# An opening array for the first transfers, and the split of the weight blocks moved in order: a hybrid attention and expert layer on eight cores

## The chip, the cores and the metric

The kernel runs on all 8 cores of one Trainium2 chip (two dies, cores 0 to 3 and 4 to 7). Every core computes 64 of the 512 tokens. The metric is the device time of the slowest core in microseconds: 374.0 us is the median of three runs (372.35 to 374.02).

## The reference, cut to what matters

```python
n = rms_norm(h, mix_norm)
proj = n @ w_in                     # qf, kf, vf, f_logit, qd, kd, vd
o_f = forgetting_attention(qf, kf, vf, cumsum(log_sigmoid(f_logit + b_f)))
o_d = differential_attention(qd, kd, vd, rel_bias_table)
h = h + concat(o_f, o_d) @ w_out
h = h + peer(rms_norm(h, peer_norm))     # product keys, 8 heads, 16 experts each, gathered rows
h = h + sigmoid(rms_norm(h, ple_norm) @ w_gate) * (p @ ple_w_proj)
```

Everything is float32, with D = 1024 and 512 tokens. Each core needs keys and values of all 512 tokens, and queries, experts and the rest of its own 64 only.

## The kernel before

Five engine programs are written out by hand, each with its own order of instructions, and meet through semaphores. SyncE (SP) issues every plain transfer, in program order, and each of its waits holds back all issues behind it.

**Split products.** The projection of keys and values is a float32 product made of three products at the fast rate: high part of the tokens by high part of the weights, low by high, and high by low. `nT_hi` and `nT_lo` hold the two parts of the turned tokens in 8 chunks of 128 channels, `w_hi` and `w_lo` the parts of the weights in a ring of 5 slots of 128x1024. A part `hi` is a copy by ScalarE (`high_part`, L1006; `first_high`, L1011, for the halves of block 0; `token_high`, L1017, which also multiplies by the norm's gain). The part `lo` is the difference: by VectorE for the tokens and for blocks 0 to 3 (`token_low`, L1257; `first_low`, L1283; `low_part`, L1277), by GpSimd for blocks 4 to 15 (L519 for block 4, in two halves, and `low_part`, L512).

**Weight blocks.** Blocks 0 to 3 are the values of the forgetting heads, 4 to 11 the eight key pairs, 12 to 15 the values of the differential heads. They come through the raw ring `w_raw` of 3 slots: `load_block` (L399) waits until the block that had the slot before is split.

**TensorE's order.** 12 products of zeros (`zero_products`, L571) run while the first transfers are under way. Then `value_chunk` (L580) runs over the 8 chunks, with 12 products of 128x512 in each (the first needs chunk 0 of the tokens and the first half of block 0), and `forget_chunk` (L608) behind each. Then come 12 units of 24 products (L643 to L651): 8 key units, one for each of blocks 4 to 11, and 4 value units that all read blocks 12 to 15, two chunks a block. `between` puts the small steps behind chunks of units: `turn_means` (L618) behind chunk 1 of the first key unit, `key_means(0)` (L671 to L676) behind chunk 5 of the second, `queries` (L659, 32 products) behind its last chunk, `turn_queries` (L764) behind chunk 4 of the third, and the scores, transposes and value products of the pairs after that. A key unit does not start before its whole block is split.

**The loop over the keys.** For each n from 0 to 8, ScalarE squares the keys of unit n (L1083), splits the raw blocks of `BLOCKS_BESIDE[n]`, and does the inverse root (`key_inverse(n)`, L1089 and L1091) and the softmax of older pairs. GpSimd takes the low part of the squares (L531) and then of the same blocks. At n = 0 ScalarE also waits for the cumulative sum of the forget gates (VectorE's scan, L1362) before `key_inverse(0)`. At n = 1 it splits block 8, and then does `query_squares` (L1063); VectorE sums them (L1374 to L1382), ScalarE takes the inverse root (L1068, L1070), VectorE scales the queries (L1387), and only then can TensorE turn them.

**The last part.** The output projection, query products and the choice of experts (TensorE and VectorE, to about 157 us) are followed by 64 gathers of 128 rows of 8 KB (L553) with the products on them, and by the gate. The time after the first gather is spent moving 67 MB.

## Time and profile before

| | us |
|---|---|
| median of three runs | 374.0 |
| the profiled execution | 374.51 |
| its span on the slowest core (core 7) | 372.0 |
| spans of the other cores | 367.6 to 370.6 |

Over the span of core 7 TensorE is busy 252.2 us (68%), VectorE 212.7 (57%), GpSimd 119.6 (32%), ScalarE 109.1 (29%). In the first 160 us TensorE is busy nearly without a break; after that the transfers run at about 340 GB/s to the end. The page's slices are 9.3 us each; its clock line gives what the throttle granted to TensorE in tenths of full speed (2.4 GHz). The span leaves out what lies around it in the execution: 374.51 - 372.0 = 2.5 us.

### The profile page before, as it was taken

Reading aid. Unit: us, or ns where it says so; the run is one execution under the profiler, and the core shown is the slowest. Engines: PE = TensorE matmul, PEld = TensorE weight load, DVE = VectorE, ACT = ScalarE, POOL = GpSimd, SP = SyncE. Lnnn points to the kernel's source line nnn. Section 1 sums busy time; section 2 is a strip of 40 time slices with the busy share of each in tenths; the row PEclk is TensorE's granted clock in tenths of the full one; section 3 lists DMA queues with packets and bytes.
Section 4 is the critical chain, followed back from the end, with each engine's and each line's share of the span. In section 5 each row is a group of like instructions: output and inputs, shape, how many; then the busy total and the mean of one; then the engine's idle time right before and its main releaser. Section 6 shows DMA issues by size and latency. Waiting matters only on the chain.

```text
span 372.0 us, 4919 instructions; the slowest of 8 cores (367.6 to 372.0 us)
## 1 busy us (share of the span) xinstructions
PE 252.2 (68%) x1834; PEld 139.3 (37%) x1834; DVE 212.7 (57%) x547; ACT 109.1 (29%) x240; POOL 119.6 (32%) x103
## 2 busy tenths in 40 slices
PE   5999999999999999788555286305344333333555
PEld 3788756777766775344211021000001000000222
DVE  0653797774567602460899974597454454444452
ACT  2564364474685301200322211120015000000023
POOL 4003264443661000143346165315333533340000
PEclk9699999999999999989655555555555555555899
DMA  6999784977107599999999999999999999999960
GB/s 94 329 335 327 266 231 135 307 269 277 56 2 270 194 278 341 322 308 290 329 336 343 344 343 344 336 347 338 321 335 336 349 344 344 338 347 340 314 228 28
DMA packets 19990, 105.21 MB, mean 283 GB/s; under 512 B 2752, under 2 KB 3816, under 8 KB 11264
## 3 DMA queue, kind: packets, MB, share of 16 engines
q0 software_dynamic: 9360, 67.11, 53.0%
q1 hardware_dynamic: 10608, 37.80, 31.3%
q8 instruction: 14, 0.23, 0.3%
q14 instruction: 8, 0.07, 0.1%
HBM read 104.64 MB, written 0.27 MB: 282 GB/s over the span
## 4 chain that ended last, share of the span: by engine, by line
DMA 39%; PE 25%; issue 15%; DVE 12%; POOL 6%; ACT 1%; SPq 1%; DVEq 0%; POOLq 0%
DMA turned_ring<-in_experts,idx 23%; DMA query_ring<-in_experts,idx 12%; PE banks L580 7%; PE banks L822 5%; DMA w_raw<-in_w_blocks 4%; POOL w_lo L512 4%; PE banks L987 2%; PE banks L649 2%; PE banks L651 2%; PE banks L650 2%; DVE turned_ring L1712 1%; POOL k_lo L531 1%; DVE first_ring L1712 1%; PE banks L608 1%; DVE spread L1722 1%
## 5 line engine op out<-in xcount | busy, mean ns | idle before, releaser
L553 POOL DMA_INDIRECT first_ring<-in_experts,idx x30 | 33.8, 1126 | 92.7 <-PE banks L987 47.2
L987 PE MATMUL banks<-first_ring,spread 128*32 128x256 f32 x240 | 31.1, 610 | 46.2 <-DVE spread L1722 46.1
L1712 DVE CUSTOM_DVE_ANT_0 first_ring<-x_dup,first_ring 128x1024 f32<-128x1024 f32 x30 | 36.7, 1225 | 27.5 <-DMA first_ring<-in_experts,idx 27.5
L1203 ACT ACTIVATE act_z<-z 128x1 f32<-128x1 f32 x64 | 12.9, 203 | 127.8 <-DVE z L1712 125.5
L987 PE MATMUL banks<-turned_ring,spread 128*32 128x256 f32 x192 | 24.2, 593 | 28.0 <-DVE spread L1722 27.2
L1712 DVE CUSTOM_DVE_ANT_0 turned_ring<-x_dup,turned_ring 128x1024 f32<-128x1024 f32 x24 | 29.3, 1221 | 22.1 <-DMA turned_ring<-in_experts,idx 22.1
L553 POOL DMA_INDIRECT turned_ring<-in_experts,idx x23 | 26.5, 1150 | 33.6 <-PE banks L987 22.0
L987 PEld LDWEIGHTS banks<-first_ring,spread 128*32 128x32 f32 x240 | 5.9, 137 | 69.9 <-DVE spread L1722 69.2
L512 POOL TENSOR_TENSOR w_lo<-w_raw,w_hi 128x1024 fp32r<-128x1024 f32 x11 | 26.6, 2428 | 8.3 <-ACT w_hi L1006 8.3
L987 PE MATMUL banks<-query_ring,spread 128*32 128x256 f32 x80 | 10.8, 634 | 25.2 <-DVE spread L1722 25.2
L643 PE MATMUL banks<-nT_hi,w_hi 128*128 128x512 f32 x64 | 26.5, 415 | 0.0
L644 PE MATMUL banks<-nT_lo,w_hi 128*128 128x512 f32 x64 | 25.1, 392 | 0.0
L645 PE MATMUL banks<-nT_hi,w_lo 128*128 128x512 f32 x64 | 25.1, 391 | 0.0
L987 PEld LDWEIGHTS banks<-turned_ring,spread 128*32 128x32 f32 x192 | 4.8, 135 | 47.0 <-DVE spread L1722 42.0
L1722 DVE TENSOR_SCALAR spread<-con,act_z,g_all 128x32 f32<-128x32 f32 x64 | 19.0, 297 | 2.9 <-ACT act_z L1203 2.1
L531 POOL TENSOR_TENSOR k_lo<-k_sq,k_hi 128x512 fp32r<-128x512 f32 x8 | 10.8, 1344 | 30.9 <-ACT k_hi L1083 30.9
L1712 DVE CUSTOM_DVE_ANT_0 query_ring<-x_dup,query_ring 128x1024 f32<-128x1024 f32 x10 | 12.2, 1223 | 12.8 <-DMA query_ring<-in_experts,idx 12.8
L1006 ACT CAST w_hi<-w_raw 128x1024 fp32r<-128x1024 f32 x15 | 15.5, 1045 | 7.5 <-DMA w_raw<-in_w_blocks 7.5
L553 POOL DMA_INDIRECT query_ring<-in_experts,idx x10 | 11.0, 1099 | 19.9 <-PE banks L987 19.0
L987 PEld LDWEIGHTS banks<-query_ring,spread 128*32 128x32 f32 x80 | 2.0, 140 | 34.0 <-DVE spread L1722 34.0
L643 PEld LDWEIGHTS banks<-nT_hi,w_hi 128*128 128x128 f32 x64 | 12.0, 188 | 5.3 <-issue 2.8
L1272 DVE TENSOR_SCALAR v_sb<-banks,small 128x512 f32<-128x512 f32 (+1 forms) x9 | 5.8, 688 | 14.0 <-PE banks L651 11.0
(243 smaller groups left out, 525.5 us busy)
## 6 DMA issues: line engine op xcount, KB each, us to landing
w_raw<-in_w_blocks SPq DMA_DIRECT2D x15, 512.0 KB, 8.0
wq_sb<-in_w_q SPq DMA_DIRECT2D x4, 1024.0 KB, 12.6
w_o<-in_w_out SPq DMA_DIRECT2D x4, 1024.0 KB, 11.3
w_query<-in_w_query SPq DMA_DIRECT2D x2, 2048.0 KB, 9.5
w_query_late<-in_w_query SPq DMA_DIRECT2D x2, 2048.0 KB, 13.9
x_sb<-in_x SPq DMA_DIRECT2D x4, 512.0 KB, 11.9
x_raw<-in_x_t SPq DMA_DIRECT2D x3, 512.0 KB, 9.8
w_g_first<-in_w_gate SPq DMA_DIRECT2D x1, 1536.0 KB, 9.6
```

Source lines behind the costliest of these rows:

```text
L512: nc.gpsimd.tensor_tensor(w_lo[:, s, :], w_raw[:, b % RAW_RING, :], w_hi[:, s, :].bitcast(F32), ALU.subtract).then_inc(lo_made, 1)
L531: nc.gpsimd.tensor_tensor(k_lo[:], k_sq[:], k_hi[:].bitcast(F32), ALU.subtract).then_inc(k_low, 1)
L553: nc.gpsimd.indirect_dma_start(out=gathered_rows(j, 0, 2 * D), out_offset=None, in_=experts, in_offset=bass.IndirectOffsetOnAxis(ap=idx[:, ...
L580: return nc.tensor.matmul(banks[:, VF_BANKS[i], :], tokens[:, c, i * P:(i + 1) * P], weight, start=first, stop=last)
L643: nc.tensor.matmul(own, hi, nT_hi[:, c, :], start=first, stop=False)
L644: nc.tensor.matmul(own, hi, nT_lo[:, c, :], start=False, stop=False)
L645: t = nc.tensor.matmul(own, lo, nT_hi[:, c, :], start=False, stop=last)
L822: t = nc.tensor.matmul(banks[quarter(r), bank, at_col:at_col + width], stationary(c), weight(c, r), start=(c == first), stop=(c == last))
L987: t = nc.tensor.matmul(banks[quarter(r), Y_BANKS[j // GROUP_PICKS], 0:QUARTER_D], spread[:, j % 2, :], gathered_rows(j, D + r * QUARTER_D, ...
L1006: nc.scalar.copy(w_hi[:, slot(b), :], w_raw[:, b % RAW_RING, :]).then_inc(hi_made, 1)
L1712: nc.vector.tensor_tensor_reduce(out=rows_in, in0=x_dup[j // GROUP_PICKS][:], in1=rows_in, scale=1.0, scalar=0.0, op0=ALU.mult, op1=ALU.ad ...
L1722: nc.vector.tensor_scalar(spread[:, j % 2, :], ident4, act_z[:, j:j + 1], g_all[:, j:j + 1], ALU.mult, ALU.mult).then_inc(spread_ready, 1)
```

## The change

**Opening.** A new input array `opening` holds, for each of the 128 partitions, the 8 gains of the norm, then chunk 0 of the tokens, the first half of block 0, chunk 1 and the second half. Two transfers bring it: 4,128 and 4,096 bytes a partition. They replace five: the gains (32 bytes a partition) and four of 2,048 bytes. `first_parts` and `mix_gain` are views of it; it lies where `v_sb` is written later. Block 0 thus no longer uses the raw ring, and the load of block 3 waits for nothing. TensorE runs 16 products of zeros in place of 12. The product `n_own` (L1302) is made in two parts.

**Order of the loads.** Blocks 4 and 5 are loaded ahead of and directly behind the token rows `x_sb`; the small arrays come after them. Before, block 4 came after all of these and block 5 after the first half of the query weights.

**Order of the splits.** ScalarE takes the high part of block 4 before the squares of the token rows (L1038), and of block 5 before it waits for the turned means. GpSimd takes the low part of block 5 before it waits for the small arrays. In the loop over the keys each later block moves: n = 0 has block 6 alone, behind `key_inverse(0)`; n = 1 has block 7, behind `query_squares`; n = 2 to 4 have 8 to 10; n = 5 has 11 and 12; n = 6 has 13 and 14; n = 7 has 15.

The diff, without its context lines where these say nothing:

```diff
@@ -78,7 +78,8 @@
-ZERO_PRODUCTS = 12
+ZERO_PRODUCTS = 16
+OPENING = 2
@@ -90,7 +91,7 @@
-def layer(nc, x_t, x, x_own, consts, own_masks, rows8, cols, peer_rows, lambdas, b_f, bucket_hot, rel_table,
+def layer(nc, opening, x_t, x, x_own, consts, own_masks, rows8, cols, peer_rows, lambdas, b_f, bucket_hot, rel_table,
...
@@ -182,6 +182,10 @@
+        opened = sb_at("opened", [P, CHUNKS + 2 * OPENING * SEQ], v_at, p_at + 256)
+        mix_gain = opened[:, 0:CHUNKS]
+        first_parts = opened[:, CHUNKS:].rearrange("p (k a n) -> p k a n", k=OPENING, a=2)
@@ -201,7 +205,8 @@
-        x_raw = sb("x_raw", [P, CHUNKS, SEQ])
+        x_raw = sb("x_raw", [P, CHUNKS - OPENING, SEQ])
+        at[0] = wide_at + CHUNKS * SEQ * 4
@@ -260,9 +265,9 @@
-        con_in, gain_in, wf_in = sem("con_in"), sem("gain_in"), sem("wf_in")
-        xt_in = [sem(f"xt_in{k}") for k in range(5)]
-        half_in = [sem(f"half_in{k}") for k in range(2)]
+        con_in, wf_in = sem("con_in"), sem("wf_in")
+        opening_in = [sem(f"opening_in{k}") for k in range(OPENING)]
+        xt_in = [sem(f"xt_in{k}") for k in range((CHUNKS - OPENING) // 2)]
@@ -322,7 +327,7 @@
-        BLOCKS_BESIDE = {0: (6, 7), 1: (8,), 2: (9,), 3: (10,), 4: (11,), 5: (12, 13), 6: (14, 15)}
+        BLOCKS_BESIDE = {0: (6,), 1: (7,), 2: (8,), 3: (9,), 4: (10,), 5: (11, 12), 6: (13, 14), 7: (15,)}
...
@@ -394,12 +403,12 @@
-                    if b >= RAW_RING:
+                    if b > RAW_RING:
-                    sp.dma_start(w_raw[:, b % RAW_RING, :], w_blocks[b]).then_inc(raw_in[b % RAW_RING], 16)
-                def load_turned(k, first, last):
-                    sp.dma_start(x_raw[:, first:last, :], x_t[:, first:last, :]).then_inc(xt_in[k], 16)
+                    sp.dma_start(w_raw[:, b % RAW_RING, :], w_blocks[b - 1]).then_inc(raw_in[b % RAW_RING], 16)
+                def load_turned(k):
+                    sp.dma_start(x_raw[:, 2 * k:2 * k + 2, :], x_t[:, 2 * k:2 * k + 2, :]).then_inc(xt_in[k], 16)
@@ -409,36 +418,31 @@
-                sp.dma_start(col[:, MIX_G:], cols[:, MIX_G:]).then_inc(gain_in, 16)
-                for k in range(2):
-                    load_turned(k, k, k + 1)
-                    sp.dma_start(w_raw[:, 0, k * 512:(k + 1) * 512],
-                                 w_blocks[0][:, k * 512:(k + 1) * 512]).then_inc(half_in[k], 16)
+                for k in range(OPENING):
+                    s = slice(CHUNKS + k * D if k else 0, CHUNKS + (k + 1) * D)
+                    sp.dma_start(opened[:, s], opening[:, s]).then_inc(opening_in[k], 16)
-                load_turned(2, 2, 4)
-                load_block(1)
-                load_turned(3, 4, 6)
-                load_block(2)
-                load_turned(4, 6, 8)
-                load_block(3)
+                for k in range((CHUNKS - OPENING) // 2):
+                    load_turned(k)
+                    load_block(k + 1)
+                load_block(K_BLOCK)
+                for i in range(TILES):
+                    sp.dma_start(x_sb[:, i, :], x[i * P:(i + 1) * P, :]).then_inc(x_wo_in[i], 16)
+                sp.dma_start(col[:], cols).then_inc(small_in, 16)
+                load_block(K_BLOCK + 1)
                 sp.dma_start(hot[:], bucket_hot).then_inc(small_in, 16)
-                for i in range(TILES):
-                    sp.dma_start(x_sb[:, i, :], x[i * P:(i + 1) * P, :]).then_inc(x_wo_in[i], 16)
-                sp.dma_start(col[:, 0:MIX_G], cols[:, 0:MIX_G]).then_inc(small_in, 16)
                 sp.wait_ge(filled, 4)
-                load_block(K_BLOCK)
                 sp.wait_ge(n_lo, CHUNKS)
-                sp.wait_ge(n_own_ready, 1)
+                sp.wait_ge(n_own_ready, 2)
                     load_query_weights(k)
-                load_block(K_BLOCK + 1)
                 sp.wait_ge(x_sq, TILES)
                     load_query_weights(k)
@@ -521,10 +525,10 @@
+                low_part(K_BLOCK + 1)
                 pool.wait_ge(small_in, 16 * SMALL_LOADS)
-                low_part(K_BLOCK + 1)
...
@@ -1006,16 +1010,17 @@
-                    act.wait_ge(half_in[k], 16)
+                    act.wait_ge(opening_in[k], 16)
-                    nc.scalar.copy(w_hi[:, slot(0), s], w_raw[:, 0, s]).then_inc(hi_made, 1)
+                    nc.scalar.copy(w_hi[:, slot(0), s], first_parts[:, k, 1, :]).then_inc(hi_made, 1)
-                    act.wait_ge(xt_in[c if c < 2 else c // 2 + 1], 16)
-                    if c == 0:
-                        act.wait_ge(gain_in, 16)
-                    nc.scalar.activation(nT_hi[:, c, :], x_raw[:, c, :], ACT.Copy,
-                                         scale=col[:, MIX_G + c:MIX_G + c + 1]).then_inc(n_hi, 1)
+                    if c < OPENING:
+                        act.wait_ge(opening_in[c], 16)
+                    else:
+                        act.wait_ge(xt_in[c // 2 - 1], 16)
+                    nc.scalar.activation(nT_hi[:, c, :], tokens_of(c), ACT.Copy,
+                                         scale=mix_gain[:, c:c + 1]).then_inc(n_hi, 1)
@@ -1033,6 +1038,7 @@
                 token_high(7)
+                high_part(K_BLOCK)
@@ -1041,14 +1047,14 @@
                 nc.scalar.activation(rstd, ln_ms, ACT.Exp, scale=-0.5).then_inc(x_ri, 1)
-                high_part(K_BLOCK)
+                high_part(K_BLOCK + 1)
                 act.wait_ge(mean_rows, 1)
-                high_part(K_BLOCK + 1)
                 act.wait_ge(f_step, 2)
+                act.wait_ge(small_in, 16 * SMALL_LOADS)
@@ -1126,8 +1132,11 @@
                 for n in range(2 * PAIRS + 1):
                         key_squares(n)
-                    for b in BLOCKS_BESIDE.get(n, ()):
-                        high_part(b)
+                    if n == 1:
+                        query_squares()
+                    if n:
+                        for b in BLOCKS_BESIDE.get(n, ()):
+                            high_part(b)
@@ -1135,10 +1144,12 @@
                         own_forget_copies()
-                        query_squares()
                         query_inverse()
                         key_inverse(n)
+                    if n == 0:
+                        for b in BLOCKS_BESIDE[n]:
+                            high_part(b)
@@ -1254,8 +1265,8 @@
-                    nc.vector.scalar_tensor_tensor(out=nT_lo[:, c, :], in0=x_raw[:, c, :],
-                                                   scalar=col[:, MIX_G + c:MIX_G + c + 1],
+                    nc.vector.scalar_tensor_tensor(out=nT_lo[:, c, :], in0=tokens_of(c),
+                                                   scalar=mix_gain[:, c:c + 1],
@@ -1280,8 +1291,8 @@
-                    nc.vector.tensor_tensor(w_lo[:, slot(0), s], w_raw[:, 0, s], w_hi[:, slot(0), s].bitcast(F32),
-                                            ALU.subtract).then_inc(dve_lo_made, 1)
+                    nc.vector.tensor_tensor(w_lo[:, slot(0), s], first_parts[:, k, 1, :],
+                                            w_hi[:, slot(0), s].bitcast(F32), ALU.subtract).then_inc(dve_lo_made, 1)
@@ -1299,9 +1310,11 @@
-                nc.vector.tensor_tensor(n_own[:], x_raw[:, :, SEQ - 1:OWN_AT - 1:-1],
-                                        col[:, MIX_G:].unsqueeze(2).to_broadcast([P, CHUNKS, OWN]),
-                                        ALU.mult).then_inc(n_own_ready, 1)
+                for own, of in ((slice(0, OPENING), first_parts[:, :, 0, SEQ - 1:OWN_AT - 1:-1]),
+                                (slice(OPENING, CHUNKS), x_raw[:, :, SEQ - 1:OWN_AT - 1:-1])):
+                    nc.vector.tensor_tensor(n_own[:, own, :], of,
+                                            mix_gain[:, own].unsqueeze(2).to_broadcast(
+                                                [P, own.stop - own.start, OWN]), ALU.mult).then_inc(n_own_ready, 1)
...
@@ -1843,14 +1856,13 @@
-                               + [np.zeros((P, 3), np.float32), by_chunks(peer_norm), by_chunks(ple_norm),
-                                  first(mix_norm).reshape(CHUNKS, P).T], axis=1),
+                               + [np.zeros((P, 3), np.float32), by_chunks(peer_norm), by_chunks(ple_norm)], axis=1),
-        "w_blocks": np.concatenate([value_blocks(vf), key_blocks(kf), key_blocks(kd), value_blocks(vd)]),
+        "w_blocks": np.concatenate([value_blocks(vf)[1:], key_blocks(kf), key_blocks(kd), value_blocks(vd)]),
@@ -1864,12 +1876,18 @@
+    mix_columns, first_block = first(mix_norm).reshape(CHUNKS, P).T, value_blocks(vf)[0]
-        arrays = dict(shared, x=rolled, x_t=rolled.T.reshape(CHUNKS, P, SEQ).transpose(1, 0, 2), x_own=by_quarters(tokens[own][::-1]),
+        turned = rolled.T.reshape(CHUNKS, P, SEQ).transpose(1, 0, 2)
+        opening = [mix_columns]
+        for k in range(OPENING):
+            opening += [turned[:, k], first_block[:, k * 512:(k + 1) * 512]]
+        arrays = dict(shared, opening=np.concatenate(opening, axis=1), x=rolled, x_t=turned[:, OPENING:],
+                      x_own=by_quarters(tokens[own][::-1]),
```

## Rows read from the trace of the kernel before

**Rows 1.** The profile's slices of core 7, TensorE's busy tenths and its clock:
```profile
PE   5999999999999999788555286305344333333555
PEclk9699999999999999989655555555555555555899
```

**Rows 2.** Spans and mean granted clocks of the cores, four of eight:
```profile
core 1: 370.3 us, clock 0.760
core 2: 370.5 us, clock 0.751
...
core 5: 367.9 us, clock 0.759
...
core 7: 372.0 us, clock 0.761
```

**Rows 3.** Timeline, start and us first: first gather of core 7, then of core 5.
```profile
156.61 1.11 POOL L553 DMA_INDIRECT first_ring<-in_experts,idx  x1 [41.68 <-DVE idx L1660]
...
152.32 1.11 POOL L553 DMA_INDIRECT first_ring<-in_experts,idx  x1 [41.63 <-DVE idx L1660]
```

**Rows 4.** Timeline of TensorE, the 32 query products: core 7, then core 5.
```profile
52.24 7.09 PE L659 MATMUL banks<-wq_sb,n_own 128*64 128x512 f32 x32
...
47.99 7.09 PE L659 MATMUL banks<-wq_sb,n_own 128*64 128x512 f32 x32
```

**Rows 5.** Timeline of TensorE on core 7, opening; idle time before and releaser in brackets:
```profile
1.31 4.81 PE L571 MATMUL banks<-c_rows 128*128 128x512 f32 x12 [1.31 <-POOL c_rows L495]
9.97 2.04 PE L580 MATMUL banks<-w_hi,nT_hi 128*128 128x512 f32 x4 [3.85 <-ACT w_hi L1011]
...
15.23 1.17 PE L580 MATMUL banks<-w_hi,nT_hi 128*128 128x512 f32 x4
```

**Rows 6.** The same opening on cores 5 (two rows), 2 and 4:
```profile
7.60 1.16 PE L580 MATMUL banks<-w_hi,nT_hi 128*128 128x512 f32 x4 [0.79 <-ACT w_hi L1011]
...
10.41 1.07 PE L580 MATMUL banks<-w_hi,nT_hi 128*128 128x512 f32 x4
...
8.99 1.61 PE L580 MATMUL banks<-w_hi,nT_hi 128*128 128x512 f32 x4 [2.46 <-ACT w_hi L1011]
...
8.44 1.16 PE L580 MATMUL banks<-w_hi,nT_hi 128*128 128x512 f32 x4 [1.64 <-ACT w_hi L1011]
```

**Rows 7.** Timeline of ScalarE on core 7, its first two pieces of work:
```profile
8.08 0.72 ACT L1017 ACTIVATE nT_hi<-x_raw,col 128x512 fp32r<-128x512 f32 x1 [6.06 <-DMA x_raw<-in_x_t]
...
9.21 0.62 ACT L1011 CAST w_hi<-w_raw 128x512 fp32r<-128x512 f32 x1 [0.41 <-DMA w_raw<-in_w_blocks]
```

**Rows 8.** TensorE's waits for GpSimd: core 1 (two rows), core 7 (one):
```profile
34.57 0.47 PE L643 MATMUL banks<-nT_hi,w_hi 128*128 128x512 f32 x1 [0.94 <-POOL w_lo L519]
43.15 0.47 PE L643 MATMUL banks<-nT_hi,w_hi 128*128 128x512 f32 x1 [1.22 <-POOL w_lo L512]
...
50.20 0.50 PE L675 MATMUL banks<-k_hi,mean_hi 128*128 128x512 f32 x1 [0.40 <-POOL k_lo L531]
```

**Rows 9.** Timeline of core 7: the chain of the queries, ScalarE, VectorE twice, TensorE:
```profile
59.37 0.60 ACT L1063 ACTIVATE q_sq<-banks 128x512 f32<-128x512 f32 x1 [0.43 <-PE banks L659]
...
61.43 0.17 DVE L1379 TENSOR_SCALAR q_ms<-q_ms 64x16 f32<-64x16 f32 x1
...
62.41 0.69 DVE L1387 TENSOR_TENSOR q_tok<-banks,q_ms 128x512 f32<-128x512 f32 x1 [0.25 <-ACT q_ms L1070]
...
63.99 0.60 PE L764 MATMUL banks<-con,q_tok 128*128 128x128 f32 x4
```

**Rows 10.** Timeline of core 4 at the same place, GpSimd and VectorE:
```profile
58.44 2.39 POOL L512 TENSOR_TENSOR w_lo<-w_raw,w_hi 128x1024 fp32r<-128x1024 f32 x1
...
60.34 0.52 DVE L1379 TENSOR_SCALAR q_ms<-q_ms 64x16 f32<-64x16 f32 x1
```

**Rows 11.** Core 7: GpSimd's last key squares, and TensorE's first product with block 15:
```profile
113.64 1.29 POOL L531 TENSOR_TENSOR k_lo<-k_sq,k_hi 128x512 fp32r<-128x512 f32 x1 [1.98 <-ACT k_hi L1083]
...
118.14 0.39 PE L649 MATMUL banks<-w_hi,nT_hi 128*128 128x512 f32 x1
```

More of the change, by code:

```diff
@@ L749, in queries @@
                 def queries():
-                    pe.wait_ge(n_own_ready, 1)
+                    pe.wait_ge(n_own_ready, 2)
                     pe.wait_ge(rel_out, 1)
```

7 lines of the change are left out of this document (4 added, 3 removed).

## The prediction

> **What bounds the kernel now.** I read the profile's slices first, then the spans of the cores, then the timeline of single engines at three places: the opening, the end of the key phase and the first gather. The slices [rows 1] show TensorE at nine tenths or more in slices 1 to 15, that is to about 150 us, and half empty later; its clock line shows one bad place in that stretch, slice 1 (9.3 to 18.6 us) at 0.6. So up to the first gather every microsecond in which TensorE starts late, runs at half clock or waits is a microsecond of the end, and hardly anything else is. Behind the first gather the transfers fill the time, and that part does not depend on when it starts: on core 7 from 156.61 to the end at 372.0 are 215.4 us, on core 5 from 152.32 to 367.9 are 215.6 us [rows 2, 3]. From the query products to the first gather it is equally rigid: 156.61 - 52.24 = 104.37 us and 152.32 - 47.99 = 104.33 us [rows 3, 4]. The cores thus differ by what happens in their first 52 us. Core 7, the slowest, started its first real product at 9.97, core 5 at 7.60 [rows 5, 6], and core 7 was the later by 4.25 us at the queries.
>
> Three losses stand there. First, the start itself: TensorE sat idle 3.85 us between the zeros and the first product on core 7. Second, the clock: the first 12 products of core 7 took 15.23 - 9.97 = 5.26 us, those of core 5 10.41 - 7.60 = 2.81 us, the same work. In the timeline core 7's products run at 1.2 GHz there; the idle time before was 3.85 us, on core 2 it was 2.46 us and the first four products were already slow (1.61 us), on core 4 it was 1.64 us and they were not (1.16 us) [rows 5, 6]. Third, waits for GpSimd: the core that starts early runs into the splits. Core 1 waited 0.94 us for block 4 and 1.22 us for block 5; core 7, late anyway, waited only 0.40 us for key squares [rows 8].
>
> **The change, part by part**, worked out for core 7, against its own span of 372.0 us.
>
> *The opening transfers.* Before, TensorE needed two landings for chunk 0: tokens (ScalarE begins at 8.08) and half of block 0 (9.21) [rows 7]; the product came 9.97 - 9.21 = 0.76 us behind the second. Now there is one landing, and both copies follow it: 0.63 us from the first copy to the second (0.72 long, overlapping) and then the same 0.76, some 1.4 us. The landing is not in the trace. Its bounds are the two landings there: as late as 9.2, since the bytes are the same (start 10.6, a loss of 0.6 us), or, since it is issued first and with packets twice as large, as early as 7.5 (start 8.9, a gain of 1.1 us). Five issues become two and the small array of gains is gone; the old half of block 0 was third in the queue, and it took two more 0.4 us issues to reach it. I take a landing at 7.9 and a start at 9.3: **-0.65 us**. The nearer row is the first landing, as that too was nearly the first in the queue.
>
> *Four more zeros.* At the full rate (2.81 us / 12 = 0.23 us) they take 0.9 us and shift the end of the zeros from 6.12 to 7.0. With a start at 9.3 the idle time falls from 3.85 to 2.3 us, between the 1.64 that kept the clock and the 2.46 that did not. I take it that the clock holds for nearly all of the first chunk: 5.26 - 2.81 = **-2.45 us**; the other bound is 0. On core 5 the zeros could end just when the data are there, which costs a fast core some tenths and the end nothing.
>
> *Inputs of the later chunks.* Core 7 would be at chunk 2 at about 15.4 in place of 18.5. Blocks 1 to 3 and the tokens come through the same queue as before, with fewer issues ahead of them, and the load of block 3 no longer waits for a split. Cost 0; if the second piece of the opening is late, up to 1 us on a core.
>
> *Blocks 4 and 5 earlier.* This takes away the wait of core 7 for key squares (VectorE's forget chain ran beside GpSimd's split of block 5, and ScalarE's squares stood behind that chain): **-0.40 us**. On core 1 it takes away 0.94 + 1.22 = 2.16 us. Without it core 7, now 3 us earlier, would have met these waits itself. The cover is the load order: the token rows land behind one more block of 512 KB, about 1.5 us at 340 GB/s. Their squares feed the turned means, which TensorE needs behind the second chunk of the first key unit, some 5 us after the squares are done today. SP now also waits for the split of block 1 before it issues the token rows; enough is in flight for that wait of some 3 us. What is queued behind are the small arrays and the query weights, needed 8 us or more after they land.
>
> *Block 6 behind the first key inverse.* ScalarE's copy comes after the forget sum and `key_inverse(0)`. The unit that needs block 6 starts behind the queries, 7.1 us after 52.24 [rows 4]; the copy and GpSimd's 2.4 us fit in, since GpSimd no longer holds up the scan before it. Cost 0, up to 1.
>
> *Block 7 behind the query squares.* This is the part that speaks against the change. Before, GpSimd split block 8 from 59.02 to 61.42, and VectorE's L1379 came at 61.43; ScalarE's inverse and L1387 at 62.41 to 63.10 followed, and TensorE turned the queries at 63.99, with 0.9 us to spare [rows 9]. Now ScalarE copies block 7 behind the squares: 59.37 + 0.5 + 1.05 = 60.9, GpSimd runs from 61.0 to 63.4, and L1379 finds it running. Core 4 shows what that does: GpSimd ran from 58.44 to 60.83, L1379 came at 60.34 and took 0.52 in place of 0.17 us, ending as GpSimd did [rows 9, 10]. So L1379 would end at 63.5, 2.0 us later, and the queries come 2.0 - 0.9 = 1.1 us too late for TensorE: **+1.15 us** on every core. The bounds are 0 (VectorE is first, or the slack grows) and 2.0.
>
> The Trainium skill, "SBUF — State Buffer", section "Who interferes with whom", says of GpSimd and such a VectorE instruction that "Whoever issues first gets the shared pair for the whole instruction". The trace agrees with its 0.52 us, though it shows only the last part of such a hold. By that rule this part costs its 1.1 us; if engines shared the port in slices instead, it would cost next to nothing.
>
> *The last blocks.* Block 15 is now split at n = 7, behind the key squares that GpSimd ends at 114.9: 117.3 at best, and TensorE wants it at 118.14 [rows 11]. 0.8 us of slack, less up to 0.5 if VectorE is in the way. Cost 0, up to 0.5. Blocks 8 to 14 keep 2.5 us or more, as their distance to the unit that uses them was a whole unit of 8 us more. One more piece of `n_own` costs VectorE 0.2 us in idle time.
>
> *Sum.* -0.65 - 2.45 - 0.40 + 1.15 = -2.35 us: core 7 ends at 369.65. The others must be looked at too, since they may end last then. Core 1 cannot start before 7.5 because of the zeros: 370.3 - 2.16 + 1.15 = 369.3. Core 2: -0.6 for its start, some -1.6 for its clock, +1.15: 369.45. So all three lie within 0.4 us, and the slowest is at 369.65. The profiled execution of 374.51 becomes 372.15; it was 0.5 above the median, so the forecast is 374.0 - 2.35, about **371.6 us**.
>
> **The rivals.**
>
> *The clock still falls.* The idle time of 2.3 us is close to the 2.46 of core 2. If the slowest core loses most of the 2.45 us again, -0.65 - 0.40 + 1.15 and perhaps 0.4 of the clock saved: 373.7 us.
>
> *The opening lands early on all cores.* Some cores had their first tokens at 4 us. Then no core starts later than the zeros allow, 7.5 to 7.8, core 7 is no longer the last, and core 1's 369.3 sets the end: -2.7, 371.3 us. The Trainium skill, "DMA: Bandwidth & Descriptors", section "Anatomy of one DMA", fits a transfer with a fixed 2.0 us and bytes over 436 GB/s; for 528 KB that is an estimate of 3.2 us, a landing at about 4 us. Core 7's first 256 KB, in at 8.08 after an issue at 1.19, disagree with that.
>
> *No price for block 7.* If VectorE gets through, 1.15 us less: 370.4 us.
>
> *The piece is too big (the slower side).* The first piece is 528 KB, and nothing can start on half of it. Before, four pieces shared the engines and the first half megabyte counted as landed only at 9.2, when about 0.8 MB had been moved; if the last packets of piece 0 come as late as those of the fourth transfer did, about 10.8, the start is 12.2, the clock is down all the same, and the sum is +2.2 - 0.4 + 1.15 = +2.95: 377.0 us. It is worse than before from a landing of 9.3 on with the clock down. Against it speaks that the earlier transfers of a queue did land first.
>
> *It does not do what it says.* The splits could be early, yet the loads late: if SP's wait for block 1's split starves the queue, token rows land 3 us later, the turned means hold TensorE for some 1.5 us and the sum is -0.9: 373.1 us.
>
> **How the numbers follow.** Forecast 0.40, at 371.6 and between 370.6 and 372.6; clock 0.20 (373.7); early opening 0.14 (371.3); no price 0.08 (370.4); too big 0.10 (377.0); late loads 0.08 (373.1). The range of 370.2 to 374.3 takes in all but the fifth and the edges of the others. About 0.5% (1.9 us, 372.1 to 375.9) is what a measurement of this kernel can tell from no change. Faster by more: 0.33 of the forecast's 0.40, 0.13, 0.08 and a little of the others, 0.56. Slower by more: most of the fifth case, and mishaps on top of the second: 0.11. Within: 0.33.
>
> **What would show it.** In the profile after: one landing ahead of ScalarE's two copies at 7.5 to 8.3 on core 7; its first product at 9 to 9.7; 12 products in 2.8 us and a clock line without a 6 in slice 1; no wait of TensorE for L512 or L519 in the first 50 us; L1379 at 2 us in place of 0.17, and a wait of TensorE before L764 of about 1.1 us, so that from the queries to the first gather it is 105.5 us in place of 104.4. The part behind the first gather should stay at 214 to 216.5 us; if that moves by 2 us, the whole argument from TensorE's start fails. A core that is last for another reason than its start would also prove it wrong.

## The result and the profile after

| | us |
|---|---|
| changed kernel, median of 10 runs | 386.91 (386.27 to 388.06) |
| kernel before, median of 10 runs | 374.27 (372.35 to 389.35) |
| ratio | 1.0355 [1.0328, 1.0382] |
| profiled execution of the changed kernel, and its span | 387.57, 385.6 (core 6) |

It is slower by 3.6%, where I had forecast 371.6 us, faster. In some executions of either kernel one or more pairs of cores run at a lower clock, as shown below, and the ratios from here on are of executions without such a pair, except this 1.0355, as the changed kernel had no other here. The spans and the mean clocks of the eight cores in the profiled execution say where to look:

```profile
core 0: 384.5 us, clock 0.690
core 1: 385.0 us, clock 0.695
core 2: 366.7 us, clock 0.753
core 3: 366.6 us, clock 0.755
core 4: 366.9 us, clock 0.755
core 5: 368.8 us, clock 0.752
core 6: 385.6 us, clock 0.692
core 7: 383.2 us, clock 0.694
```

Two kinds of cores run the same program. Four end at 366.6 to 368.8 us, below the 369.65 that my sum gave for the slowest; four end at 383.2 to 385.6 with a clock lower by 0.06. They come as pairs, (0,1) and (6,7), one on each die. The slices of core 6 show the clock at 0.9 in slice 1 and at 0.8 from slice 2 to slice 17 (counted from 0), where core 7 before had one 6 and then nines [rows 1]:

```profile
PE   8999999999999999999657186324344333333755
PEclk9988888888888888889755555555555555555599
```

The next stretches are of core 0 around the fall, of core 6 at the other end, and of core 4 for comparison. The columns kept here are the stretch, its length, TensorE's busy time and instructions, the granted clock, the DMA share and GB/s; those of the other engines are left out.

```profile
11.00:12.00 1.00, 1.00 (x6) 1.00 1.05 270
12.00:13.00 1.00, 1.00 (x6) 0.84 0.95 291
13.00:14.00 1.00, 1.00 (x6) 0.81 1.00 287
```

```profile
165.00:170.00 5.00, 4.52 (x68) 0.81 0.91 286
170.00:175.00 5.00, 5.00 (x82) 0.85 0.59 199
175.00:180.00 5.00, 4.05 (x61) 1.00 1.01 320
```

```profile
30.00:40.00 10.00, 10.00 (x49) 1.00 0.99 308
80.00:120.00 40.00, 39.00 (x207) 1.00 0.44 154
```

TensorE is busy throughout at 0.81 of full speed, which is neither of the clock's two levels (1.2 and 2.4 GHz), from 12 us on cores 0 and 1, from 14 us on cores 6 and 7, until 173 to 175 us, some 4 us behind the first gather. I call such a pair held. The four other cores stay at 1.00 up to their first gathers and are at 0.81 only for 5 to 7 us, from 162 to 164 us on. All 13 recorded executions of the changed kernel here had at least one held pair (36 of 52 pairs); of the kernel before, by their times, 2 of 10 had (389.35 and 386.49 us). The two cores of a pair were always held together.

What a held pair costs can be read off two rows of core 4 and two of core 6, the query products and the first gather (core 4 first, then core 6):

```profile
45.95 7.09 PE L663 MATMUL banks<-wq_sb,n_own 128*64 128x512 f32 x32
...
151.38 1.11 POOL L557 DMA_INDIRECT first_ring<-in_experts,idx  x1 [38.87 <-DVE idx L1673]
```

```profile
52.03 8.63 PE L663 MATMUL banks<-wq_sb,n_own 128*64 128x512 f32 x32
...
169.62 1.11 POOL L557 DMA_INDIRECT first_ring<-in_experts,idx  x1 [44.03 <-DVE idx L1673]
```

The same 32 products take 8.63 us in place of 7.09. Up to the queries core 6 loses 52.03 - 45.95 = 6.1 us (0.4 of it because its first product came later, 7.60 against 7.23), from there to the first gather 117.6 - 105.4 = 12.2 us: 18.3 of the 18.7 us between the two spans. Behind the first gather it is 216.0 us on core 6 and 215.5 on core 4, about the 215.4 to 215.6 of the kernel before.

The Trainium skill, "TensorE: Matmul & The Clock Gate", Part 1, warns of just such a state: a peak-current limiter that takes a whole die to 13/16 of the clock while three or more of its cores run dense matmuls, and holds it there while the load lasts; zeros as data don't start it. The trace agrees in the level (0.81) and the hold. No row shows 0.81 while zeros ran, but the falls at 12 to 14 us came well behind the zeros, so this tests little. It differs in the place (pairs, while the other pair of the die stays at 1.00 to its first gather with the same work) and in that the kernel before, as dense on all cores, escaped it in 8 of 10 executions.

The rest of the profile is what the change itself did. The opening on core 7, ScalarE and then TensorE:

```profile
5.49 0.72 ACT L1022 ACTIVATE nT_hi<-opened 128x512 fp32r<-128x512 f32 x1 [3.47 <-DMA opened<-in_opening]
6.12 0.60 ACT L1015 CAST w_hi<-opened 128x512 fp32r<-128x512 f32 x1
```

```profile
1.31 6.56 PE L575 MATMUL banks<-c_rows 128*128 128x512 f32 x16 [1.31 <-POOL c_rows L499]
7.71 1.07 PE L584 MATMUL banks<-w_hi,nT_hi 128*128 128x512 f32 x4
```

The piece is used from 5.49 us on, in place of 8.08 and 9.21 [rows 7], and the first product follows the zeros at once, at 7.71 in place of 9.97 [rows 5]. ScalarE's second copy had ended at 6.72, so on this core the 16 zeros, and no longer the landing, set the start. On the eight cores ScalarE begins at 4.7 to 6.5 and TensorE at 6.86 to 7.89 us. And on core 4, block 7's split on GpSimd beside the query sums on VectorE, with TensorE's wait (before: [rows 10]):

```profile
54.70 2.38 POOL L516 TENSOR_TENSOR w_lo<-w_raw,w_hi 128x1024 fp32r<-128x1024 f32 x1 [3.25 <-ACT w_hi L1010]
```

```profile
55.15 1.96 DVE L1392 TENSOR_SCALAR q_ms<-q_ms 64x16 f32<-64x16 f32 x1
```

```profile
58.66 0.66 PE L768 MATMUL banks<-con,q_tok 128*128 128x128 f32 x4 [0.79 <-DVE q_tok L1400]
```

GpSimd ends at 57.08 and VectorE's scalar multiply, which came 0.45 us behind the split's start, at 57.11: it ended only with the split, as forecast. It took 1.96 us, where 0.52 stood in [rows 10] and 0.17 in [rows 9].

### The profile page after: what moved, and what is told of

Read it like the earlier page. It is cut to its first block, busy times and chain, and to the rows that moved or that the text cites. A ratio compares the mean times of both kernels' runs of the same rounds, so it can differ in the third digit from the quotient of the medians.

```text
span 385.6 us, 4925 instructions; the slowest of 8 cores (366.6 to 385.6 us)
## 1 busy us (share of the span) xinstructions
PE 272.6 (71%) x1838; PEld 156.1 (40%) x1838; DVE 205.7 (53%) x548; ACT 108.7 (28%) x240; POOL 119.8 (31%) x103
## 4 chain that ended last, share of the span: by engine, by line
PE 47%; DMA 37%; DVE 7%; issue 5%; ACT 2%; SPq 0%; POOL 0%; DVEq 0%; ACTq 0%; POOLq 0%
DMA turned_ring<-in_experts,idx 22%; DMA query_ring<-in_experts,idx 13%; PE banks L826 7%; PE banks L584 5%; PE banks L647 4%; PE banks L649 4%; PE banks L648 4%; DMA w_raw<-in_w_blocks 3%; PE banks L653 2%; PE banks L663 2%; PE banks L654 2%; PE banks L655 2%; PE banks L991 2%; PE banks L729 1%; DVE turned_ring L1725 1%
## 5 line engine op out<-in xcount | busy, mean ns | idle before, releaser
L557 POOL DMA_INDIRECT first_ring<-in_experts,idx x30 | 35.6, 1186 | 92.5 <-PE banks L991 44.4
L991 PE MATMUL banks<-first_ring,spread 128*32 128x256 f32 x240 | 32.0, 626 | 45.2 <-DVE spread L1735 45.1
L557 POOL DMA_INDIRECT turned_ring<-in_experts,idx x23 | 23.6, 1026 | 31.9 <-PE banks L991 22.7
L647 PE MATMUL banks<-nT_hi,w_hi 128*128 128x512 f32 x64 | 29.3, 457 | 0.0
L991 PE MATMUL banks<-query_ring,spread 128*32 128x256 f32 x80 | 10.8, 634 | 25.4 <-DVE spread L1735 25.4
L649 PE MATMUL banks<-nT_hi,w_lo 128*128 128x512 f32 x64 | 27.7, 433 | 0.0
L648 PE MATMUL banks<-nT_lo,w_hi 128*128 128x512 f32 x64 | 27.7, 433 | 0.0
L1725 DVE CUSTOM_DVE_ANT_0 query_ring<-x_dup,query_ring 128x1024 f32<-128x1024 f32 x10 | 12.2, 1224 | 13.3 <-DMA query_ring<-in_experts,idx 13.3
L557 POOL DMA_INDIRECT query_ring<-in_experts,idx x10 | 12.5, 1246 | 21.7 <-PE banks L991 20.8
L647 PEld LDWEIGHTS banks<-nT_hi,w_hi 128*128 128x128 f32 x64 | 13.9, 218 | 5.6 <-issue 3.3
L649 PEld LDWEIGHTS banks<-nT_hi,w_lo 128*128 128x128 f32 x64 | 14.0, 218 | 2.8
## 6 DMA issues: line engine op xcount, KB each, us to landing
w_query<-in_w_query SPq DMA_DIRECT2D x2, 2048.0 KB, 11.5
```

Of the source, the lines that this page charges most:

```text
L557: nc.gpsimd.indirect_dma_start(out=gathered_rows(j, 0, 2 * D), out_offset=None, in_=experts, in_offset=bass.IndirectOffsetOnAxis(ap=idx[:, ...
L647: nc.tensor.matmul(own, hi, nT_hi[:, c, :], start=first, stop=False)
L648: nc.tensor.matmul(own, hi, nT_lo[:, c, :], start=False, stop=False)
L649: t = nc.tensor.matmul(own, lo, nT_hi[:, c, :], start=False, stop=last)
L991: t = nc.tensor.matmul(banks[quarter(r), Y_BANKS[j // GROUP_PICKS], 0:QUARTER_D], spread[:, j % 2, :], gathered_rows(j, D + r * QUARTER_D, ...
L1725: nc.vector.tensor_tensor_reduce(out=rows_in, in0=x_dup[j // GROUP_PICKS][:], in1=rows_in, scale=1.0, scalar=0.0, op0=ALU.mult, op1=ALU.ad ...
```

## The experiments

Three chips carried them: 7, 3 and 4. The one of the measurement above has no number here and may be one of these or a fourth. Each group has its own runs of the kernel before. Held executions are counted apart; a median in us is of all executions, where nothing else is said.

**Group 1, chip 7.** The first suspects are the zeros, the order of the splits, and that nothing lies between zeros and products.

`e1`, the changed kernel with the old number of zeros:
```diff
-ZERO_PRODUCTS = 16
+ZERO_PRODUCTS = 12
```


> The changed kernel with 12 products of zeros in place of 16, all else as changed. In the changed kernel six cores of eight went from the zeros to the real products without idle time, the granted clock fell to 0.81 on cores 0, 1, 6 and 7 at 12 to 14 us and stayed there to 170 us, and those cores ended at 383 to 386 us against 366.6 to 368.8 us. Theory 1 (no pause): the clock falls where the zeros run straight into products at the full rate. The zeros would end 0.9 us earlier here while the data land at 4.8 to 6.5 us (products possible at 6.2 to 7.9 us), so some cores get a pause of up to 1.3 us and fewer pairs fall: if none, about 370 us, else 385 us still. Theory 2 (order of splits and loads, the removed waits of TensorE): no difference, 386 us. Theory 3 (four more zeros alone): 370 us in all executions.

Measured: 374.96 us, 0.9936 [0.9906, 0.9967], none of 10 held.

`e2`, the kernel before with 16 zeros:


> The kernel before with 16 products of zeros in place of 12. Theory 1 (no pause): the cores that start at 7.4 to 7.6 us (1, 3, 5) would lose their pause, those that start at 8.2 to 10 keep one of 0.5 to 2.9 us; so the clock falls to 0.81 on some pairs in some executions, 386 us then, and 373 us otherwise. Theory 2 (order): no fall beyond what the kernel before has, 372 to 374 us. Theory 3 (zeros alone): 0.81 in all executions, 388 us.

Measured: 376.83 us, 0.9991 [0.9959, 1.0022], none of 10 held.

`e3`, the kernel before with the load order, the split order and `BLOCKS_BESIDE` of the change, without opening and zeros:


> The kernel before with the new order of loads and splits alone: no opening array, 12 products of zeros. Theory 1 (no pause): the pauses of 0.8 to 3.9 us stay, the clock stays at full speed; gain from the waits for blocks 4 and 5 (core 1: 2.2 us, core 7: 0.4 us), loss of about 0.8 us from L1379 behind block 7's low part: 373.5 to 374.5 us. Theory 2 (the denser work of TensorE from 33 us on lets the clock fall): 386 us or more. Theory 3: as theory 1.

Measured: 377.08 us, 0.9994 [0.9968, 1.0021], 1 of 10 held.

`e4`, the changed kernel, its first real product behind the third chunk's high part:
```diff
-                    pe.wait_ge(n_hi, c + 1)
+                    pe.wait_ge(n_hi, c + 1 if c else 3)
```


> The changed kernel, 16 zeros, but TensorE's first real product waits until three chunks of the tokens have their high part (9.5 to 11.3 us in the changed kernel) in place of one. That makes a pause of 2 to 3.5 us between zeros and products on every core. Theory 1 (no pause): the clock does not fall to 0.81; the first products may run at 1.2 GHz for some us; the start is 2.5 to 4 us later, ending at 371 to 375 us. Theory 2 (order) and theory 3 (16 zeros): 0.81 all the same, 388 to 390 us.

Measured: 378.85 us, 1.005 [1.0026, 1.0075], none of 10 held; the products start at 9.8 to 11.5 us.

This chip does something else with every kernel: the slices of core 0 in `e1` and in `e4` show short dips to 0.81 (before took 377.08 us here), and of 31 executions of the kernel before none was held.

```profile
PEclk9988998999999999998555555555555555555799
```

```profile
PEclk9898998899999999969655555555555555555799
```

So the group says next to nothing of the long hold. But it was the first sign that the measured loss doesn't belong to the program alone: with 12 zeros the changed kernel is faster than before by 0.6% here.

**Group 2, chip 3**, with the changed kernel itself as control.

`e5`, the changed kernel unaltered:


> The changed kernel as it is, on the chip of this group, as the control: the chip of the first four experiments let the clock dip to 0.81 for some 15 us at a time in every kernel (the one before at 377.1 us), which the chip of the prediction did not. Theory 1 (no pause between zeros and products): 0.81 held from about 14 us to the first gather on some or all pairs of cores, 384 to 389 us. Theory 4 (it is that one chip's own behaviour): no held fall here, about 374 us.

Measured: 371.65 us (370.17 to 386.68), 0.9909 [0.9881, 0.9937]; 2 of 6 held, where the kernel before had 5 of 15.

`e6`, with 12 zeros:


> The changed kernel with 12 zeros, beside the control. Theory 1: pauses of 0.3 to 1.6 us on most cores as in the first such run, no held fall, 371 to 375 us. Theory 2 (the order of splits and loads holds TensorE too busy): as the control. Theory 4: as the control.

Measured: 2 of 4 held (386.6 and 387.88), the others 371.69 and 372.01 us: too few for a ratio.

`e7`, with 8 zeros:


> The changed kernel with 8 zeros: they end near 4.8 us, still at 1.2 GHz, so every core has a pause of 1.5 to 3.5 us. Theory 1: no held fall; the first chunk may run at 1.2 GHz, up to 2.5 us: 371 to 376 us. Theory 2: as the control.

Measured: 372.14 us, 0.9923 [0.9897, 0.9949]; 2 of 6 held.

`e8`, the kernel before with 24 zeros:


> The kernel before with 24 zeros: they end at about 8.5 to 9.5 us, so all but the latest cores go without a pause from zeros into products, with no opening array and the old orders. Theory 1: 0.81 held on several pairs in most executions, 386 to 391 us. Theory 2 (orders) and theory 5 (the opening array with its earlier real products): no held fall, 373 to 376 us.

Measured: 373.59 us, 0.9965 [0.9937, 0.9993]; 1 of 10 held.

On this chip the changed kernel is faster than before: its four executions without a held pair have a median of 371.3 us against 374.4, a gain of 3.1 us where 2.35 was forecast. The number of zeros matters neither for the time of the changed kernel (medians of those executions of 371.3, 371.9 and 371.7 us with 16, 12 and 8) nor, in so few executions, visibly for the holds.

**Group 3, chip 4.**

`e9`, the changed kernel unaltered:


> The changed kernel itself, as the control of this group, to see on which chip the long fall of the granted clock (0.81 on pairs of cores from about 12 us to about 170 us) comes. Theory 'the change causes it' (the products start at 6.9 to 7.9 us behind 16 zeros without a pause): at least half of the executions have a pair of cores held at 0.81 and end at 386 us or more, and clearly more of them than of the kernel before in the same group. Theory 'the chip decides, and chance': the share of executions with a held pair is that of the kernel before in the same group, and the others take 371 to 372 us (ratio 0.990 to 0.994).

Measured: 370.76 us, 0.9889 [0.9846, 0.9932]; 2 of 7 held. The kernel before: 11 of 23.

`e10`, GpSimd makes block 7's low part behind VectorE's query sums:
```diff
+                    if n == 1:
+                        pool.wait_ge(q_step, 2)
                     for b in BLOCKS_BESIDE.get(n, ()):
                         low_part(b)
```


> After with one wait more: GpSimd makes the low part of block 7 only when VectorE has done the query means (L1395). It prices the one loss of my sum that is the change's own, the scalar multiply of L1392 that took 1.96 us beside GpSimd's 2.39 us instead of 0.52 us, and TensorE's wait of 0.79 us at L768. Theory 'the shared port costs what the wait shows': L1392 takes about 0.5 us again, the wait at L768 goes, undisturbed executions end 0.7 to 1.2 us before those of the control. Theory 'it is hidden anyway': same time as the control within 0.3 us. On the held pairs it should change nothing.

Measured: undisturbed executions 370.1, 368.3, 370.0, 0.9854 [0.9787, 0.9921]; 5 of 8 held, hence a median of 385.84.

`e11`, the opening alone, with the orders of loads and splits of before:
```diff
-                low_part(K_BLOCK + 1)
                 pool.wait_ge(small_in, 16 * SMALL_LOADS)
...
+                low_part(K_BLOCK + 1)
                 for n in range(2 * PAIRS):
```
and the same for `load_block`, `high_part` and `BLOCKS_BESIDE`.


> After with the load and split orders of before put back, so the opening array (with 16 zeros) alone. Theory 'the early, even start behind the zeros brings the held clock': as many executions with a held pair as the control. Theory 'the later splits bring it': as few as before. Undisturbed time by my sum: the start gains (opening and zeros about 3.1 us) without the block terms (0.40 of gain, 1.15 of loss): 370.5 to 371.5 us, about 0.7 us under the control.

Measured: 0.9971 [0.9927, 1.0015], undisturbed about 373.7 us; 9 of 14 held. The undisturbed time missed my 370.5 to 371.5. TensorE's waits for GpSimd, on core 1 and then on core 4 (two), say why:

```profile
34.97 0.47 PE L647 MATMUL banks<-nT_hi,w_hi 128*128 128x512 f32 x1 [2.35 <-POOL w_lo L523]
...
32.60 0.47 PE L647 MATMUL banks<-nT_hi,w_hi 128*128 128x512 f32 x1 [0.38 <-POOL w_lo L523]
41.93 0.47 PE L647 MATMUL banks<-nT_hi,w_hi 128*128 128x512 f32 x1 [1.96 <-POOL w_lo L516]
```

The early start runs into the splits of blocks 4 and 5: seven of the eight cores have one wait of 1.7 to 2.7 us there (core 3 has none over 0.4), some a shorter one too. The profile of the changed kernel has no such wait in its first 50 us.

`e12`, all but the opening (orders and 16 zeros in the kernel before):


> Before with the load and split orders of after and with 16 zeros, so everything but the opening array. Theory 'the opening array brings the held clock': as few executions with a held pair as before. Theory 'zeros and orders together bring it': as many as the control. Undisturbed: 373 to 374.5 us, since the products still wait for separate transfers and their start stays at 8 to 10 us.

Measured: 0.9944 [0.99, 0.9987], undisturbed about 372.6; 7 of 12 held.

**Group 4, chip 4 again.**

`e13`, the changed kernel:


> The changed kernel again as control, beside the kernel before. On two chips the executions with a pair of cores held at 0.81 were 4 of 13 for it and 16 of 38 for the kernel before. Theory 'the chip and chance decide': again about the same share as the kernel before of this group, undisturbed time 370 to 372 us, ratio 0.988 to 0.993. Theory 'on some chips the changed kernel alone trips it, as in the first measurement (13 of 13 against 2 of 10)': nearly all executions at 386 us or more while before mostly stays at 374.

Measured: 4 of 6 held (386.4 to 387.9), the others 369.8 and 370.1 us. The kernel before: 5 of 16 held.

`e14`, the edit of `e10`:


> The wait of GpSimd for VectorE's query means once more, as only 3 undisturbed executions carried its time. If the shared port costs what TensorE's wait at L768 showed (0.79 us), undisturbed executions are 0.6 to 1.2 us below the control of this group and the ratio to the kernel before is 0.984 to 0.990; if e10's 370.0 us was chance, they are level with the control. The share of held pairs is as in the control by every theory but chance.

Measured: 370.06 us, 0.9898 [0.9858, 0.9938]; 3 of 8 held. Core 2 of its profile, VectorE, GpSimd and TensorE:

```profile
55.98 0.17 DVE L1394 TENSOR_SCALAR q_ms<-q_ms 64x16 f32<-64x16 f32 x1
...
56.41 2.39 POOL L516 TENSOR_TENSOR w_lo<-w_raw,w_hi 128x1024 fp32r<-128x1024 f32 x1 [3.63 <-DVE q_ms L1397]
...
58.54 0.60 PE L770 MATMUL banks<-con,q_tok 128*128 128x128 f32 x4
```

The multiply takes 0.17 us, TensorE's wait is gone, and from the queries to the first gather it is 151.16 - 46.78 = 104.4 us on core 2, against 151.93 - 46.49 = 105.4 on the same core in `e9`. The term is 1.06 us in the trace. In the times it is hardly to be seen: over groups 3 to 5 the undisturbed executions have medians of 370.4 us (10 of the changed kernel) and 370.0 us (8 of `e10` and `e14`).

`e15`, the edit of `e4`:


> The pause of 2.7 to 4.4 us between the zeros and the first real product, on a chip that may hold pairs at 0.81 (the chip of e4 held none in any kernel but one execution). Theory 'products straight behind the zeros trip it': far fewer held pairs than in the control. Theory 'dense products of the key section trip it, wherever they start': the same share as in the control. Undisturbed about 3 to 4 us above the control (374 to 375.5 us).

Measured: 375.57 us, 1.0049 [1.0025, 1.0073]; none of 12 held. This is the first kernel on this chip without one. What the pause does on core 1, TensorE's opening and its stretches:

```profile
1.31 6.66 PE L575 MATMUL banks<-c_rows 128*128 128x512 f32 x16 [1.31 <-POOL c_rows L499]
11.85 2.07 PE L584 MATMUL banks<-w_hi,nT_hi 128*128 128x512 f32 x4 [3.88 <-ACT nT_hi L1022]
```

```profile
12.00:13.00 1.00, 1.00 (x3) 0.50 1.04 303
...
16.00:20.00 4.00, 4.00 (x16) 0.82 0.99 328
20.00:30.00 10.00, 10.00 (x45) 1.00 0.87 282
```

On five of the eight cores (1, 3, 5, 6, 7) the clock is at 0.50, that is 1.2 GHz, for all or part of the first products, and goes over to 1.00; on the others the pause is as long as 2.9 us and they start at full clock (four products in 1.19 us). The 0.82 between 16 and 20 us is the mean of 0.50 and 1.00, with the change at about 17.4 us.

**Group 5, chip 4 again.** Both pauses with the edit of `e10`.

`e16`, the changed kernel:


> The changed kernel as control of the two pauses. Every theory expects of it what its chip gives: on the chip of e9 and e13 6 of 13 executions had a held pair, so about half here if that chip comes again; all of them if the first chip does. Undisturbed 370 to 371.5 us.

Measured: 7 of 10 held, hence 386.71 us; the others 369.9 to 371.4, 0.9923 [0.9887, 0.9959]. The kernel before: 5 of 19.

`e17`, short pause (`c + 1 if c else 2`):


> The version of e10 and e14 with the first real product behind the split of the second piece (n_hi 2), so a pause of about 1 to 2 us behind the zeros. Theory 'any pause between zeros and products keeps the pairs from being held': 0 or 1 executions in 8 with a held pair, undisturbed 370.5 to 372 us, and by the median of all executions it would be the fastest of all on a chip that holds pairs. Theory 'only a long pause helps, in which the clock falls to 0.50 and the products start slowly on some cores': the same share as the control.

Measured: 6 of 9 held, hence 387.56 us; the others 370.4 to 370.6, 0.9909 [0.988, 0.9938]. Its profile caught pairs (0,1) and (2,3) held. Core 0, the first product and the fall:

```profile
8.39 1.20 PE L586 MATMUL banks<-w_hi,nT_hi 128*128 128x512 f32 x4 [0.69 <-ACT nT_hi L1024]
```

```profile
12.00:13.00 1.00, 1.00 (x6) 1.00 1.05 315
13.00:14.00 1.00, 1.00 (x5) 0.82 0.96 332
```

The products start 1.0 us later than on core 0 of the changed kernel (7.40), and the clock falls about 1 us later. That the fall follows the start isn't shown by this: on cores 6 and 7 of the changed kernel it fell at 14 us, later than here, with starts at 7.60 and 7.71.

`e18`, long pause:


> The version of e10 and e14 with the pause of e15 (n_hi 3; 2.1 to 3.9 us there). Theory 'the pause keeps the pairs from being held': again none or one execution with a held pair, as in e15 (0 of 12), and undisturbed 374 to 375.5 us. Theory 'e15 was chance': the share of the control.

Measured: 374.81 us, 1.001 [0.9989, 1.0032]; 2 of 12 held, one of them only a part of the time (378.6 us).

The counts on chip 4, executions with a held pair of all that were recorded:

| kernel | held | median of the others, us |
|---|---|---|
| before | 21 of 58 | 374.4 |
| changed (`e9`, `e13`, `e16`) | 13 of 23 | 370.4 |
| changed, block 7 later (`e10`, `e14`) | 8 of 16 | 370.0 |
| the same, short pause (`e17`) | 6 of 9 | 370.5 |
| opening alone (`e11`) | 9 of 14 | 373.7 |
| orders and zeros (`e12`) | 7 of 12 | 372.6 |
| long pause (`e15`, `e18`) | 2 of 24 | 375.2 |

Long pause against the three rows that start straight or nearly so behind the zeros, 2 of 24 against 27 of 48: by chance less than once in a thousand, if executions are independent of each other, which isn't shown. Within its own group the difference stands too: 0 of 12 against 7 of 14 in group 4, 2 of 12 against 13 of 19 in group 5. The changed kernel against before, 13 of 23 against 21 of 58: chance would give such a difference once in seven, so chip 4 alone doesn't show that the change raises the share. The first measurement, 13 of 13 against 2 of 10, speaks for it, but its chip isn't known and it wasn't seen again.

## Why the prediction was wrong, point by point

**The step that failed** is the clock in the sum. I read [rows 1] as one bad place, slice 1, and priced the change on TensorE's clock with that place alone ("I take it that the clock holds for nearly all of the first chunk"), with full clock from there to the first gather. In the measurement the clock at 0.81 cost some 18 us of that stretch on a held core. No term and no rival held it; the slower rival I had named (the piece too big, 377.0) is a different thing and didn't occur: ScalarE had the piece at 5.49 us, not at 10.8. The warning of the Trainium skill named above would have been the rival: by the rule the busy stretch to 157 us runs at 13/16, and the nines of [rows 1] speak against it for one execution only. The three times of the kernel before, 372.35 to 374.02, could easily miss what comes in one execution of three to five.

**What starts the hold** stays open; the runs narrow it. Shown on chip 4: with 2.1 to 4.9 us of idle TensorE ahead of the products, where five of eight cores have the clock at 0.50 in their first products, holds are rare; with 0 to 2.1 us (`e17` has the upper end) they are frequent. That fits the change, whose products begin straight behind the zeros, while in the kernel before the four cores of [rows 5, 6] pause for 0.79 to 3.85 us and two of them start slowly. Not shown: whether the pause, the slow start or merely the later start does it (all go together in `e15` and `e18`), and which part of the change brings it: the opening alone and all but the opening have about the same share. Two runs speak against simple answers. The profile of `e12` has pauses on seven cores, 3.02 and 3.27 us on two of them, and 7 of its 12 executions were held. In that of `e7`, on chip 3, six cores did their first four products at 1.2 GHz (2.04 us) behind 0.75 to 1.79 us of idle time, and 2 of its 6 executions were held, as with its control; so few can't exclude an effect. Also open is why the first measurement held the changed kernel every time; whether a later group ran on its chip can't be told. Chip 3 and chip 4 hold both kernels at times, chip 7 has dips instead.

**The opening** was mis-sized: "a landing at 7.9 and a start at 9.3" was ScalarE at 5.49 and a start at 7.71 on core 7, -2.26 us instead of -0.65. Its rival, the early landing on all cores, is what happened. The estimate with the Trainium skill's "DMA: Bandwidth & Descriptors", "Anatomy of one DMA", a landing at about 4 us, was nearer than my row: ScalarE's first copy came at 4.74 to 6.49. That fit is one of transfers issued by GpSimd, while SyncE issues these, so the nearness proves little.

**Four more zeros**, -2.45 us: the first chunk on core 7 did run at full clock. But not for the sake of the four: with 12 zeros the changed kernel starts as fast and is level (`e6`, two executions without a held pair, 371.69 and 372.01 us, against 371.3), and 16 or 24 of them in the kernel before give 0.1% and 0.35%. The early landing removed the pause and with it the slow start; the sum counted the gain at the wrong part. It also took the zeros for full-rate products (0.9 us for four, an end at 7.0). They aren't at first, though the clock column reads 1.00 there; their durations say otherwise: the 8 zeros of `e7` take 3.78 us, 0.47 each, twice the 0.23 of a product at full clock, and the 16 on core 7 end at 1.31 + 6.56 = 7.87 us. And the bound of 2.46 us for the idle time that loses the clock was too high: core 6 of the kernel before started slowly (four products in 2.04 us) behind 2.35, so a pause of 2.3 us would not have been safe.

**Inputs of the later chunks**, 0: right; only one wait of TensorE over 0.3 us stood there in the profile of the changed kernel, 0.33 on core 6.

**Blocks 4 and 5 earlier**: -0.40 for core 7 was far too small as a price of this part. I had written that core 7, 3 us earlier, would have met these waits itself, and then not counted them. `e11` shows them, 1.7 to 2.7 us each; the undisturbed time is 373.7 without the orders and 370.4 with them. For the sum as a whole it made no difference, as the changed kernel has no such wait. In the kernel before, which starts late, the same orders gave nothing (`e3`, 0.9994). On chip 4 the opening alone is worth 0.7 us (374.4 to 373.7), orders and zeros 1.8 (372.6), and all together 4.0 (370.4). That the two together give more than their sum rests on the waits in the traces: the times alone, of five executions each, don't show it ([0.9927, 1.0015], [0.99, 0.9987] and [0.9846, 0.9932]).

**Block 6 and block 15**, 0: no wait for either showed.

**Block 7 behind the query squares**, +1.15: right, with 1.06 measured. L1379, now L1392, took 1.96 us, and from the queries to the first gather it is 105.44 us against a forecast of 105.5. `e14` removes it by one wait. The rival of no price fell. The rule that the prediction drew from the Trainium skill, "SBUF — State Buffer", "Who interferes with whom", held: the multiply ended 0.03 us behind GpSimd's 2.38 us.

**Behind the first gather**: 214.1 to 216.9 us, also on held cores, against a forecast of 214 to 216.5; only core 5 is above.

So the sum, 369.65 for the slowest span, was one for cores at full clock. Those that were not held ended at 366.6 to 368.8 us, and executions without a held pair gained 3.1 us on chip 3 and 4.0 on chip 4, against 2.35: nearer to the early opening, and partly luck, as the parts missed in both directions. The change was measured with half of the cores and more below full clock.

## What to carry to other kernels

In a kernel like this one, which keeps TensorE busy on all cores for 150 us, the clock of one profiled execution says little of the next: read the clock of every core, and count the executions in which pairs are held, before a forecast is made from one profile. When one edit brings TensorE to a place earlier and another makes the data there ready earlier, price the pair, and ask of each alone what it runs into. GpSimd's split behind VectorE's short steps on the query sums cost nothing that the trace shows; beside them it made one of them take 1.8 us longer (1.96 against 0.17) and cost TensorE 1.06.

A version that beats both in every execution wasn't found: `e14` is the fastest when nothing is held (370.0 us), and the long pause, which rarely is, costs 4.8 us of its own (375.2 against 370.4) and so ends within 0.5% of the kernel before (1.001, 1.0049).

## What the runs showed of the hardware

The third clock value: 0.81 of full speed, on both cores of a pair (0,1), (2,3), (4,5) or (6,7) (one execution of `e18`, held for a part of the time, had its two cores at mean clocks of 0.719 and 0.728), from 12 to 14 us to some 4 us behind the first gather, with the other pair of the same die at 1.00 up to its own first gather. It costs some 16 us: held executions of the changed kernel on chip 4 end at 386.2 to 388.4 us, the others at 369.8 to 371.4. Chips, or occasions, differ in it: every execution of the changed kernel in the first measurement, about a third to a half of the executions on chips 3 and 4, and short dips with one hold in 71 on chip 7, with which the kernel before took 377.08 in place of 374.4 us. On chip 4 the holds of the kernel before were spread over all four pairs, those of the changed kernel almost all on (0,1) and (2,3) (16 of 17); nothing here explains that.
